# The fourth weight half interleaved with the x tiles at the layer boundaries, its low parts subtracted on GpSimd

## The chip, the cores and the metric

One core of one Trainium2 chip runs the program. The metric is the device time of one execution in microseconds (us), the median of several executions.

## The reference

A decoder trunk of two layers over 320 tokens (256 of a prompt, 8 times 8 samples), D_MODEL 1024, D_FF 2816, all in float32. Each sub-layer stands between two RMS norms:

```python
def trunk(x, p, bpool, bsc, bcf, pos0, P):
    h = x
    for i in range(DEPTH):
        f = swiglu(rmsnorm(h, P['g_f1_pre'][i]), P['w_f1_gate'][i], P['w_f1_up'][i], P['w_f1_down'][i])
        h = h + 0.5 * rmsnorm(f, P['g_f1_post'][i])
        mo, a1, a2, a3 = mixer(rmsnorm(h, P['g_mix_pre'][i]), bpool[i], bsc[i], bcf[i], pos0, P, i)
        h = h + rmsnorm(mo, P['g_mix_post'][i])
        f = swiglu(rmsnorm(h, P['g_f2_pre'][i]), P['w_f2_gate'][i], P['w_f2_up'][i], P['w_f2_down'][i])
        h = h + 0.5 * rmsnorm(f, P['g_f2_post'][i])
        gate = jax.nn.sigmoid(rmsnorm(h, P['g_ple_pre'][i]) @ P['w_ple_gate'][i])
        h = h + rmsnorm((p[i] @ P['w_ple_proj'][i]) * gate, P['g_ple_post'][i])
    return rmsnorm(h, P["g_final"]), jnp.stack(npool), jnp.stack(nsc), jnp.stack(ncf)
```

The mixer is one input projection, three branches (causal pooling, a short convolution, a convolution of 31 taps with a layer norm), their gates and an output projection.

## The kernel before

Tokens lie along the free axis: `h` and every activation is 8 tiles of 128 features by 320 tokens. A float32 operand is split in two, a high part rounded to fp32r and a low part, the difference, and a product is three matmuls of 128x320: high by high, high by low, low by high (`products`, L467 to L469). Weights come in pairs of 4 halves; a half is 128x1024 (128x1408 in the down projections) and makes one tile of 128 outputs. For each half ScalarE copies `raw` to `w_hi_sb` (L832), and VectorE subtracts, `w_lo_sb` = `raw` - `w_hi_sb` (L1172). SyncE loads the next pair into `raw` once the low parts are made (`w_lo`).

Every engine has its own program, written out by hand; each runs in its order and waits on semaphores. The places of this change are the boundaries, where a sub-layer's output is normed and added to `h` and the next sub-layer's x is made of it. Boundary 0 stands behind the first FFN (its first pair is `glu`), 1 behind the mixer (`f2_up`), 2 behind the second FFN (`pg`), 3 behind the embedding of layer 0 (`f1_up` of layer 1). At each:

- TensorE sums the squares over the features (L571, L580), ScalarE takes the root (L845), VectorE the reciprocal (L1190), TensorE spreads it over the partitions (L594). It fills some waits with matmuls whose result nobody reads (`keep_warm`, L563).
- VectorE then makes 8 tiles of `h`: `step` (L1217) multiplies by the spread row, which is in PSUM, and `new_h` (L1222, at boundary 3 L1205) adds to `h` in SBUF. The first high tile of x is VectorE's too (L1257, `x_hi` tile 0); tiles 1 to 7 are ScalarE's (L895).
- The low tiles of x are shared out: odd ones VectorE (`x_low`, L1232), even ones GpSimd (`boundary_x`, L1637), for which ScalarE makes a scaled copy of `h` (L879).
- TensorE's `first_pair` (L492 on) goes tile by tile over x with three of the four halves: six products with the high tile, as soon as it is there (L505, L506), three with the low tile (L509). Then come the 24 products of the fourth half (`products`), whose low part VectorE makes at the end of the tiles (`split(*nxt, 3)`).

At boundary 2 the last products of an input projection (`project`) are kept by VectorE and ScalarE (`keep_product`) on the way, and GpSimd adds squares as well (L1643). At the end of the program five chunks of y are multiplied by a row and a gain and stored; GpSimd makes part of two of them (L1805), VectorE the other three (L1606).

Of the kernel before, what the change touches and what calls it, by code (L numbers as in the profile page):

```python
# [110 lines left out]
def trunk(nc, x, par, side, early, w_proj, g_rows, streams, y, states):  # L111
    with ExitStack() as ctx:
# [68 lines left out]
        PROJ_BANKS = (0, 1, 2, 4, 5, 6, 3, 2)  # L181
        PROJ_DVE = 3
        PROJ_ACT = DT - EARLY - PROJ_DVE

# [168 lines left out]
        G_ROW = [hist[:, (2 if c is None else c) * CW:(3 if c is None else c + 1) * CW] for _, c in CHUNKS]  # L353
        HG = [bg[:, :, :].rearrange("p k t -> p (k t)")[:, 0:CW], cc[:, :, :].rearrange("p k t -> p (k t)")[:, 0:CW]]
        SQ_OUT = win[:, :, :].rearrange("p k w -> p (k w)")[:, 0:CW]
        SQ_OUT_DVE = cc[:, :, :].rearrange("p k t -> p (k t)")[:, CW:2 * CW]
# [16 lines left out]

        POOL_X = (0, 2, 4, 6)
        win_flat = win[:, :, :].rearrange("p k w -> p (k w)")
        SCALED_H = {0: pmf[:, :], 2: pmf[:, :], 4: win_flat[:, 0:T], 6: win_flat[:, T:2 * T]}

# [7 lines left out]
        def _(sp):  # L385
# [66 lines left out]
            sp.dma_start(hist[:, 0:3 * CW], g_rows).then_inc(rows_in, 16)  # L452
            for n, i in enumerate((2, 3, 4)):
                sp.wait_ge(y_dve, n + 1)
                sp.dma_start(y[:, i * CW:(i + 1) * CW], HT[i]).then_inc(stored, 16)
# [4 lines left out]
        def _(pe):  # L460
            WARM_SIG, WARM_ROOT, WARM_X = 6, 3, 9
            WARM_FIRST, WARM_SECOND = 12, 2
# [28 lines left out]

            def first_pair(L, ph, xl, new_hi):  # L492

                def wait_hi(k):
# [31 lines left out]
                wait_half(L, ph, 0, 3)
                if ph == "pg":
# [37 lines left out]
            def sums(L, name):  # L565

                n = WT if name == "ln" else DT
                tailed = name in TAILED
                pe.wait_ge(summed, v_sq(L, name, n - 1))
                for t in range(3):  # L570
                    mm = pe.matmul(ps[:, STATB, t:t + 1], ssq[:, t * P:(t + 1) * P], ones[:, 0:1], start=t == 0,  # L571
                                   stop=not tailed, skip_group_check=True)
                if tailed:

                    if name == "post4":
                        keep_warm(WARM_ROOT)
                    pe.wait_ge(squared, v_sq(L, name, n - 1))
                    for t in range(3):
                        n = min(P, T - t * P)
                        mm = pe.matmul(ps[0:n, STATB, t:t + 1], sq[:, 1, t * P:t * P + n], ones[:, 0:1], start=False,  # L580
                                       stop=True, skip_group_check=True)
                mm.then_inc(stat_full, 1)
# [132 lines left out]
            for L in range(DEPTH):  # L715
# [109 lines left out]
        def _(act):  # L825
# [37 lines left out]
            def last_output(src, L, name, m, par, gain, nxt):  # L863

                square(src, L, name, m, par)
                act.activation(f[:, m, :], src, ACT.Copy, scale=cur[:, COL[gain] + m:COL[gain] + m + 1]).then_inc(f_out, 1)
                finish_root(L, name)
                split(*nxt, 3)

# [5 lines left out]
            def scaled(L, n, m, gain):  # L875

                if m == 2:
                    act.wait_ge(x_lo_pool, v_pool_x(L, n, 0))
                act.activation(SCALED_H[m], h[:, m, :], ACT.Copy,  # L879
                               scale=cur[:, COL[gain] + m:COL[gain] + m + 1]).then_inc(gh_ready, 1)  # L880

            def chase(L, n, pre, gain):

                act.wait_ge(h_ready, L * 4 * DT + n * DT + 1)
                scaled(L, n, 0, gain)
                if n == 1:
                    keep_product(L, 1)
                if n == 2:
                    keep_product(L, DT - 2)
                for m in range(1, DT + 1):  # L890
# [276 lines left out]
        def _(dve):  # L1167
# [39 lines left out]
            def boundary(L, n, b, post, pre, gain, nxt):  # L1207
# [28 lines left out]
                if n == 2:  # L1236
                    keep_product(L, EARLY)
                    keep_product(L, EARLY + 1)
                if n == 3:
# [4 lines left out]
                if n == 2:  # L1244
                    keep_product(L, EARLY + 2)
                if n == 3:
# [11 lines left out]
                step(1)  # L1258
                new_h(1)
                for i in range(2, DT):  # L1260
                    step(i)
# [341 lines left out]
            dve.wait_ge(rows_in, 16)  # L1603
            for i in (2, 3, 4):
                b = CHUNKS[i][0]
                dve.scalar_tensor_tensor(HT[i], HT[i], rinv[:, b:b + 1], G_ROW[i], ALU.mult, ALU.mult).then_inc(y_dve, 1)  # L1606

        @block.gpsimd
        def _(pool):  # L1610
# [5 lines left out]
            def hidden(L, ph, which, pair):  # L1616

                for g in range(2):
# [11 lines left out]
                    pool.tensor_tensor(lo, gb[:, g:g + 1, :], hi.bitcast(F32), ALU.subtract).then_inc(mid_ready, 1)  # L1630

            def boundary_x(L, n):
                for m in POOL_X:
                    wait_alone(gh_ready, v_pool_x(L, n, m))
                    if m == 0:
                        wait_alone(x0_hi, L * 4 + n + 1)
                    pool.tensor_tensor(x_lo[:, m, :], SCALED_H[m], x_hi[:, m, :].bitcast(F32), ALU.subtract).then_inc(x_lo_pool, 1)  # L1637
                    if n == 2 and m:
                        i = m // 2
# [67 lines left out]
            for L in range(DEPTH):  # L1707
                tap_of_3 = iter(range(1, CK))
                with pool.Fori(0, PAIRS["f1_up"]) as i:
                    hidden(L, "f1_up", 0, i)  # L1710

                wait_alone(step_t, L * 4 * DT + 1)

# [70 lines left out]
                for t in (1, 3):  # L1784
                    pool.wait_ge(yc_hi, L * WT + 2 + t // 2 + 1)
                    pool.tensor_tensor(y1_lo[:, t, :], cc[:, t, :], y1_hi[:, t, :].bitcast(F32), ALU.subtract).then_inc(yc_odd, 1)
                add_branch(2)
                boundary_x(L, 1)
                with pool.Fori(0, PAIRS["f2_up"]) as i:
                    hidden(L, "f2_up", 1, i)  # L1790
                boundary_x(L, 2)
                if L + 1 < DEPTH:
                    boundary_x(L, 3)
            wait_alone(h_ready, LAST * 4 * DT + 3 * DT)
# [7 lines left out]
            wait_alone(rows_in, 16)  # L1802
            for i in range(2):
                pool.wait_ge(h_new, i + 1)
# [114 lines left out]
```

## Time and profile before

| | before |
|---|---|
| median of 3 executions | 1549.3 us (1548.51 to 1550.12) |
| the profiled execution | 1549.52 us |
| its span | 1547.5 us |
| TensorE busy | 1530.3 us (99%) |
| VectorE busy | 1038.2 us (67%) |
| ScalarE busy | 717.9 us (46%) |
| GpSimd busy | 652.3 us (42%) |

The span is that of the profile, all times below are counted from its start, and 2.0 us of the execution's time lie around it. A row of the timeline is: start in us, duration in us, engine, line, operation, output<-inputs, shape, count, and in brackets the idle time of the engine before it with what ended it. PE is TensorE, DVE VectorE, ACT ScalarE, POOL GpSimd.

### The profile page before, as it was taken

Reading aid. Unit: us, or ns where it says so; the run is one execution under the profiler, and the core shown is the slowest. Engines: PE = TensorE matmul, PEld = TensorE weight load, DVE = VectorE, ACT = ScalarE, POOL = GpSimd, SP = SyncE. Lnnn points to the kernel's source line nnn.
Section 4 is the critical chain, followed back from the end, with each engine's and each line's share of the span. In section 5 each row is a group of like instructions: output and inputs, shape, how many; then the busy total and the mean of one; then the engine's idle time right before and its main releaser. Section 6 shows DMA issues by size and latency. Waiting matters only on the chain.

```text
span 1547.5 us, 27988 instructions
## 1 busy us (share of the span) xinstructions
PE 1530.3 (99%) x10370; PEld 1521.0 (98%) x10370; DVE 1038.2 (67%) x1577; ACT 717.9 (46%) x1064; POOL 652.3 (42%) x693
## 2 busy tenths in 40 slices
PE   9999999999999999999999999999999999999997
PEld 9999999999999999999999999999999999999997
DVE  7555437999886755634885554389998876555356
ACT  6333335445466433433663333355455654334346
POOL 3755203499321555500147551045973317554011
PEclk9999999999999999999999999999999999999998
DMA  6444432444443544532334454334444335445422
GB/s 221 163 160 173 180 129 82 164 144 157 163 148 110 186 162 137 209 141 102 125 129 161 145 193 169 119 109 141 160 163 137 132 125 191 157 140 204 143 73 82
DMA packets 53208, 229.29 MB, mean 148 GB/s; under 512 B 3856, under 2 KB 3984, under 8 KB 49040
## 3 DMA queue, kind: packets, MB, share of 16 engines
q1 hardware_dynamic: 52560, 226.07, 42.6%
q10 hardware_dynamic: 576, 2.26, 0.4%
q8 instruction: 45, 0.74, 0.2%
q14 instruction: 27, 0.22, 0.0%
HBM read 225.27 MB, written 3.04 MB: 148 GB/s over the span
## 4 chain that ended last, share of the span: by engine, by line
PE 95%; DVE 3%; issue 1%; ACT 1%; POOL 0%; DVEq 0%; POOLq 0%; ACTq 0%
PE ps L467 29%; PE ps L469 29%; PE ps L468 29%; PE ps L509 1%; PE ps L505 1%; PE ps L506 1%; DVE h L1222 1%; DVE ga L1217 0%; DVE w_lo_sb L1172 0%; PE ps L541 0%; POOL x_lo L1637 0%; PE ps L646 0%; PE ps L587 0%; PE ps L571 0%; PE ps L647 0%
## 5 line engine op out<-in xcount | busy, mean ns | idle before, releaser
L1172 DVE TENSOR_TENSOR w_lo_sb<-raw,w_hi_sb 128x1024 fp32r<-128x1024 f32 (+1 forms) x388 | 552.9, 1426 | 227.5 <-ACT w_hi_sb L832 227.0
L467 PE MATMUL ps<-x_hi,w_hi_sb 128*128 128x320 f32 x2232 | 693.3, 311 | 1.7 <-DVE w_lo_sb L1172 1.7
L832 ACT ACTIVATE w_hi_sb<-raw 128x1024 fp32r<-128x1024 f32 (+1 forms) x388 | 429.1, 1111 | 564.6 <-PE ps L469 477.5
L469 PE MATMUL ps<-x_hi,w_lo_sb 128*128 128x320 f32 x2232 | 689.6, 309 | 0.0
L468 PE MATMUL ps<-x_lo,w_hi_sb 128*128 128x320 f32 x2232 | 689.6, 309 | 0.0
L467 PEld LDWEIGHTS ps<-x_hi,w_hi_sb 128*128 128x128 f32 x2232 | 419.0, 188 | 4.0 <-DVE w_lo_sb L1172 2.5
L468 PEld LDWEIGHTS ps<-x_lo,w_hi_sb 128*128 128x128 f32 x2232 | 419.0, 188 | 0.8
L469 PEld LDWEIGHTS ps<-x_hi,w_lo_sb 128*128 128x128 f32 x2232 | 419.0, 188 | 0.0
L467 PE MATMUL ps<-mid_hi,w_hi_sb 128*128 128x320 f32 x704 | 217.4, 309 | 0.0
L468 PE MATMUL ps<-mid_lo,w_hi_sb 128*128 128x320 f32 x704 | 217.4, 309 | 0.0
L469 PE MATMUL ps<-mid_hi,w_lo_sb 128*128 128x320 f32 x704 | 217.4, 309 | 0.0
L1637 POOL TENSOR_TENSOR x_lo<-pmf,x_hi 128x320 fp32r<-128x320 f32 x14 | 14.4, 1027 | 404.0 <-ACT pmf L879 251.5
L1622 POOL TENSOR_TENSOR gb<-ga,gb 128x320 f32<-128x320 f32 x88 | 79.9, 908 | 213.9 <-DVE gb L1299 213.8
L1625 POOL TENSOR_TENSOR gb<-gb,sg 128x320 f32<-128x320 f32 x88 | 146.2, 1661 | 15.6 <-POOL gb L1622 12.6
L1299 DVE TENSOR_TENSOR ga<-ps,rb 128x320 f32<-128x320 f32 x168 | 81.5, 486 | 95.9 <-PE ps L469 68.1
L467 PEld LDWEIGHTS ps<-mid_hi,w_hi_sb 128*128 128x128 f32 x704 | 132.2, 188 | 0.0
L469 PEld LDWEIGHTS ps<-mid_hi,w_lo_sb 128*128 128x128 f32 x704 | 132.2, 188 | 0.0
L468 PEld LDWEIGHTS ps<-mid_lo,w_hi_sb 128*128 128x128 f32 x704 | 132.2, 188 | 0.0
L1372 DVE SCALAR_TENSOR_TENSOR ps<-cbuf,cur,ps 128x256 f32<-128x256 f32 x348 | 108.1, 378 | 0.0
L1299 DVE TENSOR_TENSOR gb<-ps,rb 128x320 f32<-128x320 f32 x104 | 50.7, 487 | 55.5 <-PE ps L469 55.4
L1630 POOL TENSOR_TENSOR mid_lo<-gb,mid_hi 128x320 f32 x88 | 81.6, 927 | 14.7 <-POOL mid_hi L1628 14.7
L837 ACT ACTIVATE sq<-ps 128x320 f32<-128x320 f32 x48 | 21.0, 437 | 113.8 <-PE ps L469 113.8
(223 smaller groups left out, 1642.8 us busy)
## 6 DMA issues: line engine op xcount, KB each, us to landing
raw<-in_w_f_up SPq DMA_DIRECT2D x86, 1024.0 KB, 5.2
raw<-in_w_f_dn SPq DMA_DIRECT2D x32, 1408.0 KB, 6.0
raw<-in_w_gate SPq DMA_DIRECT2D x24, 1024.0 KB, 5.2
raw<-in_w_out SPq DMA_DIRECT2D x12, 1024.0 KB, 5.3
raw<-in_w_glu SPq DMA_DIRECT2D x8, 1024.0 KB, 5.2
raw<-in_w_short SPq DMA_DIRECT2D x8, 1024.0 KB, 5.3
raw<-in_w_wo SPq DMA_DIRECT2D x8, 1024.0 KB, 5.3
raw<-in_w_pg SPq DMA_DIRECT2D x8, 1024.0 KB, 5.3
```

The source lines that it names most:

```text
L467: pe.matmul(out, whi, rhs_hi, start=start, stop=False, skip_group_check=True)
L468: pe.matmul(out, whi, rhs_lo, start=False, stop=False, skip_group_check=True)
L469: return pe.matmul(out, wlo, rhs_hi, start=False, stop=stop, skip_group_check=True)
L505: pe.matmul(out, w_hi_sb[:, j, w], x_hi[:, k, :], start=k == 0, stop=False, skip_group_check=True)
L832: act.activation(w_hi_sb[:, j, 0:n], raw[:, j, 0:n], ACT.Copy).then_inc(w_hi, 1)
L837: act.activation(sq[:, par, :], src, ACT.Square).then_inc(squared, 1)
L1172: dve.tensor_tensor(w_lo_sb[:, j, 0:n], raw[:, j, 0:n], w_hi_sb[:, j, 0:n].bitcast(F32), ALU.subtract).then_inc(w_lo, 1)
L1299: dve.tensor_tensor(out, ps[:, bank, 0:T], rb[:, :], ALU.mult).then_inc(moved, 1)
L1372: dve.scalar_tensor_tensor(dst, src, cur[:, c:c + 1], before, ALU.mult, ALU.add).then_inc(tap, 1)
L1622: pool.tensor_tensor(gb[:, g, :], ga[:, g, :], gb[:, g, :], ALU.mult).then_inc(swi, 1)
L1625: pool.tensor_tensor(gb[:, g, :], gb[:, g, :], sg[:, g, :], ALU.mult).then_inc(swi, 1)
L1630: pool.tensor_tensor(lo, gb[:, g:g + 1, :], hi.bitcast(F32), ALU.subtract).then_inc(mid_ready, 1)
```

## The change

1. At boundaries 0, 1 and 3 (`FOUR`) the fourth half's three products of tile k stand in the loop over the tiles, behind the low products of tile k, and not behind the loop. At boundary 1 the first of them waits for the PSUM bank.
2. At these boundaries the low part of the fourth half is made by GpSimd, in two instructions of 128x512 (`fourth_half`), as soon as ScalarE has made the high part. VectorE's `split(*nxt, 3)` goes; VectorE passes the semaphore on behind its last `x_low`.
3. At all boundaries the low tile 0 of x moves from GpSimd (and ScalarE's scaled copy) to VectorE, behind `new_h(1)`.
4. At boundary 2 the fourth half is split early: on ScalarE ahead of the last output, on VectorE ahead of the reciprocal; one of the kept projections moves from VectorE to ScalarE.
5. At boundary 3 there are more matmuls that nobody reads: 10 for 6 and 6 for 3.
6. At the end GpSimd multiplies four chunks by the gain, not two, and VectorE's order of the last three is 2, 4, 3.

```diff
-        PROJ_DVE = 3
+        PROJ_DVE = 2
...
+        HG += [gate[:, :, :].rearrange("p k t -> p (k t)")[:, n * CW:(n + 1) * CW] for n in range(2)]
...
-        POOL_X = (0, 2, 4, 6)
+        POOL_X = (2, 4, 6)
...
+        FOUR = (0, 1, 3)
...
-            WARM_SIG, WARM_ROOT, WARM_X = 6, 3, 9
+            WARM_SIG, WARM_ROOT, WARM_X, WARM_SQ = 10, 3, 9, 6
...
             def first_pair(L, ph, xl, new_hi):
+                n, at, _ = new_hi
...
                         mm = with_lo(j, k)
                         if k == DT - 1:
                             mm.then_inc(halves_done, 1)
+                    if n in FOUR:
+                        if k in (0, DT // 2):
+                            pe.wait_ge(pool_w, v_pool_w(at, n, k // (DT // 2)))
+                        if k == 0 and n == 1:
+                            pe.wait_ge(f_out, v_f(at, 1, DT - 1))
+                        mm = products(ps[:, FIRST_BANKS[3], 0:T], 3, k * P, x_hi[:, k, :], x_lo[:, k, :], k == 0, k == DT - 1)
+                        if k == DT - 1:
+                            mm.then_inc(halves_done, 1)
+                if n in FOUR:
+                    return
                 wait_half(L, ph, 0, 3)
...
                     if name == "post4":
-                        keep_warm(WARM_ROOT)
+                        keep_warm(WARM_SQ)
...
                 square(src, L, name, m, par)
+                if name == "post3":
+                    split(*nxt, 3)
                 act.activation(f[:, m, :], src, ACT.Copy, scale=cur[:, COL[gain] + m:COL[gain] + m + 1]).then_inc(f_out, 1)
                 finish_root(L, name)
-                split(*nxt, 3)
+                if name != "post3":
+                    split(*nxt, 3)
...
                 if n == 2:
                     keep_product(L, EARLY)
-                    keep_product(L, EARLY + 1)
+                    split(*nxt, 3)
                 if n == 3:
                     split(*nxt, 1)
                 invert(L, post)
...
                 if n == 2:
-                    keep_product(L, EARLY + 2)
+                    keep_product(L, EARLY + 1)
...
                 step(1)
                 new_h(1)
+                x_low(0)
                 for i in range(2, DT):
                     step(i)
                     new_h(i)
                     if i - 1 not in POOL_X:
                         x_low(i - 1)
                 x_low(DT - 1)
-                split(*nxt, 3)
+                if n in FOUR:
+                    dve.wait_ge(pool_w, v_pool_w(L, n, 1))
+                    dve.sem_inc(w_lo, 1)
...
-            for i in (2, 3, 4):
+            for i in (2, 4, 3):
                 b = CHUNKS[i][0]
-                dve.scalar_tensor_tensor(HT[i], HT[i], rinv[:, b:b + 1], G_ROW[i], ALU.mult, ALU.mult).then_inc(y_dve, 1)
+                if i < len(HG):
+                    dve.wait_ge(hg_ready, i + 1)
+                    dve.tensor_scalar(HT[i], HG[i], rinv[:, b:b + 1], None, ALU.mult).then_inc(y_dve, 1)
+                else:
+                    dve.scalar_tensor_tensor(HT[i], HT[i], rinv[:, b:b + 1], G_ROW[i], ALU.mult, ALU.mult).then_inc(y_dve, 1)
...
+            def fourth_half(L, n, ph, of):
+                wait_alone(w_hi, v_half(of, ph, 0, 3))
+                for p in (0, 1):
+                    cols = slice(p * (DT // 2) * P, (p + 1) * (DT // 2) * P)
+                    pool.tensor_tensor(w_lo_sb[:, 3, cols], raw[:, 3, cols], w_hi_sb[:, 3, cols].bitcast(F32), ALU.subtract).then_inc(pool_w, 1)
...
+                fourth_half(L, 0, "glu", L)
                 wait_alone(step_t, L * 4 * DT + 1)
                 boundary_x(L, 0)
...
+                fourth_half(L, 1, "f2_up", L)
                 boundary_x(L, 1)
...
                 if L + 1 < DEPTH:
+                    fourth_half(L, 3, "f1_up", L + 1)
                     boundary_x(L, 3)
...
-            for i in range(2):
+            for i in range(4):
                 pool.wait_ge(h_new, i + 1)
                 pool.tensor_tensor(HG[i], HT[i], G_ROW[i], ALU.mult).then_inc(hg_ready, 1)
```

How the instructions stand, at boundary 0 of layer 0. GpSimd's program behind the last hidden tile of the first FFN, before and then in the changed kernel (lines are those of each kernel; `w_lo_sb<-raw,w_hi_sb` is the subtraction of weights, `x_lo` that of x):

```order
L1630 TENSOR_TENSOR mid_lo<-gb,mid_hi 128x320
L1709 REGISTER_ALU
L1709 COMPARE_AND_BRANCH
L1637 TENSOR_TENSOR x_lo<-pmf,x_hi 128x320 [waits step_t,gh_ready,x0_hi]
L1637 TENSOR_TENSOR x_lo<-pmf,x_hi 128x320 [waits gh_ready]
L1637 TENSOR_TENSOR x_lo<-win,x_hi 128x320 [waits gh_ready] x2
```

```order
L1659 TENSOR_TENSOR mid_lo<-gb,mid_hi 128x320
L1743 REGISTER_ALU
L1743 COMPARE_AND_BRANCH
L1666 TENSOR_TENSOR w_lo_sb<-raw,w_hi_sb 128x512 [waits w_hi]
L1666 TENSOR_TENSOR w_lo_sb<-raw,w_hi_sb 128x512
L1671 TENSOR_TENSOR x_lo<-pmf,x_hi 128x320 [waits step_t,gh_ready]
L1671 TENSOR_TENSOR x_lo<-win,x_hi 128x320 [waits gh_ready] x2
```

Two subtractions of 512 columns stand where the low tile 0 of x stood, and wait for ScalarE's high part alone.

VectorE's program at the same boundary from the reciprocal on, before and then changed (`ga<-f,ps` is `step`, `h<-h,ga` is `new_h`):

```order
L1190 RECIPROCAL rinv<-root 128x3 [waits root_ready]
L1217 TENSOR_TENSOR ga<-f,ps 128x320 [waits f_out,bc_full]
L1222 TENSOR_TENSOR h<-h,ga 128x320 [waits step_t]
L1257 TENSOR_SCALAR x_hi<-h,cur 128x320 [waits h_ready]
L1217 TENSOR_TENSOR ga<-f,ps 128x320
L1222 TENSOR_TENSOR h<-h,ga 128x320 [waits step_t]
L1217 TENSOR_TENSOR gb<-f,ps 128x320
L1222 TENSOR_TENSOR h<-h,gb 128x320 [waits step_t]
L1232 SCALAR_TENSOR_TENSOR x_lo<-h,cur,x_hi 128x320 [waits xhi_ready]
```

```order
L1211 RECIPROCAL rinv<-root 128x3 [waits root_ready]
L1238 TENSOR_TENSOR ga<-f,ps 128x320 [waits f_out,bc_full]
L1243 TENSOR_TENSOR h<-h,ga 128x320 [waits step_t]
L1278 TENSOR_SCALAR x_hi<-h,cur 128x320 [waits h_ready]
L1238 TENSOR_TENSOR ga<-f,ps 128x320
L1243 TENSOR_TENSOR h<-h,ga 128x320 [waits step_t]
L1253 SCALAR_TENSOR_TENSOR x_lo<-h,cur,x_hi 128x320 [waits x0_hi]
L1238 TENSOR_TENSOR gb<-f,ps 128x320
L1243 TENSOR_TENSOR h<-h,gb 128x320 [waits step_t]
```

One `x_low` has come in behind the second `new_h`.

TensorE's program at the same boundary, the last products of tile 0 and the first of tile 1, before and then changed:

```order
L506 MATMUL ps<-x_hi,w_lo_sb 128x320
L509 MATMUL ps<-x_lo,w_hi_sb 128x320 [waits x_lo_pool]
L509 MATMUL ps<-x_lo,w_hi_sb 128x320 x2
L505 MATMUL ps<-x_hi,w_hi_sb 128x320 [waits xhi_ready]
L506 MATMUL ps<-x_hi,w_lo_sb 128x320
```

```order
L515 MATMUL ps<-x_hi,w_lo_sb 128x320
L518 MATMUL ps<-x_lo,w_hi_sb 128x320 [waits x_ready]
L518 MATMUL ps<-x_lo,w_hi_sb 128x320 x2
L475 MATMUL ps<-x_hi,w_hi_sb 128x320 [waits pool_w]
L476 MATMUL ps<-x_lo,w_hi_sb 128x320
L477 MATMUL ps<-x_hi,w_lo_sb 128x320
L514 MATMUL ps<-x_hi,w_hi_sb 128x320 [waits xhi_ready]
```

Three products of the fourth half stand between two tiles, and the low tile 0 is waited for on VectorE's semaphore.

## Rows read from the trace of the kernel before

**Rows 1.** The page, part 1: busy us, share, instructions
```profile
PE 1530.3 (99%) x10370; PEld 1521.0 (98%) x10370; DVE 1038.2 (67%) x1577; ACT 717.9 (46%) x1064; POOL 652.3 (42%) x693
```

**Rows 2.** Timeline of TensorE at boundary 0 of layer 0
```profile
245.60 0.39 PE L505 MATMUL ps<-x_hi,w_hi_sb 128*128 128x320 f32 x1 [0.65 <-DVE x_hi L1257]
...
247.16 0.70 PE L509 MATMUL ps<-x_lo,w_hi_sb 128*128 128x320 f32 x3 [0.44 <-POOL x_lo L1637]
...
248.58 0.60 PE L509 MATMUL ps<-x_lo,w_hi_sb 128*128 128x320 f32 x3
...
249.90 0.60 PE L509 MATMUL ps<-x_lo,w_hi_sb 128*128 128x320 f32 x3
```

**Rows 3.** Timeline of ScalarE, VectorE and GpSimd at the same boundary
```profile
243.08 1.05 ACT L832 ACTIVATE w_hi_sb<-raw 128x1024 fp32r<-128x1024 f32 x1
...
244.54 0.49 DVE L1222 TENSOR_TENSOR h<-h,ga 128x320 f32<-128x320 f32 x1
...
245.07 0.39 DVE L1257 TENSOR_SCALAR x_hi<-h,cur 128x320 fp32r<-128x320 f32 x1
...
245.88 0.50 DVE L1222 TENSOR_TENSOR h<-h,ga 128x320 f32<-128x320 f32 x1
245.90 1.20 POOL L1637 TENSOR_TENSOR x_lo<-pmf,x_hi 128x320 fp32r<-128x320 f32 x1 [76.24 <-DVE ga L1217]
...
247.38 0.54 DVE L1232 SCALAR_TENSOR_TENSOR x_lo<-h,cur,x_hi 128x320 fp32r<-128x320 f32 x1
```

**Rows 4.** Timeline of GpSimd and VectorE at boundary 2 of layer 0
```profile
737.30 1.13 POOL L1643 TENSOR_TENSOR bg<-bg 128x320 f32<-128x320 f32 x1
737.61 1.17 DVE L1232 SCALAR_TENSOR_TENSOR x_lo<-h,cur,x_hi 128x320 fp32r<-128x320 f32 x1
```

**Rows 5.** By source (durations ns min/median/max), and a timeline behind boundary 0
```profile
L1805 POOL TENSOR_TENSOR bg<-cbuf,hist x1: 1270/1270/1270, 1536.8 to 1536.8; 128x512 f32<-128x512 f32 x1
...
L1183 DVE COPY ssq<-bg x5: 321/322/508, 256.3 to 1269.9; 128x320 f32<-128x320 f32 x5
...
255.24 1.38 POOL L1720 COPY cbuf<-hist 128x240 f32<-128x240 f32 x1
256.30 0.51 DVE L1183 COPY ssq<-bg 128x320 f32<-128x320 f32 x1
```

**Rows 6.** Timeline of ScalarE, VectorE and TensorE at boundary 1 of layer 0
```profile
491.28 1.05 ACT L832 ACTIVATE w_hi_sb<-raw 128x1024 fp32r<-128x1024 f32 x1
...
493.12 0.49 DVE L1222 TENSOR_TENSOR h<-h,ga 128x320 f32<-128x320 f32 x1
...
495.74 0.73 PE L509 MATMUL ps<-x_lo,w_hi_sb 128*128 128x320 f32 x3 [0.45 <-POOL x_lo L1637]
```

**Rows 7.** Boundary 3: timeline, then windows (us, busy of PE, PEld, DVE, ACT, POOL, clock, DMA)
```profile
766.06 0.83 PE L571 MATMUL ps<-ones,ssq 128*128 128x1 f32 x6 [0.58 <-DVE ssq L1186]
...
768.93 1.05 ACT L832 ACTIVATE w_hi_sb<-raw 128x1024 fp32r<-128x1024 f32 x1
769.16 1.20 DVE L1172 TENSOR_TENSOR w_lo_sb<-raw,w_hi_sb 128x1024 fp32r<-128x1024 f32 x1
...
774.69 0.47 PE L505 MATMUL ps<-x_hi,w_hi_sb 128*128 128x320 f32 x1
...
768.00:770.00 2.00, 2.00 (x11) 1.93 (x12) 1.84 (x3) 1.23 (x3) 0.00 (x0) 0.58 0.04 8
...
774.00:776.00 2.00, 2.00 (x12) 2.00 (x11) 1.93 (x5) 1.94 (x5) 0.12 (x1) 0.72 0.00 0
```

**Rows 8.** Timeline of TensorE at boundary 2, the fourth half's first product, layers 0 and 1
```profile
745.74 0.42 PE L467 MATMUL ps<-x_hi,w_hi_sb 128*128 128x320 f32 x1 [0.30 <-DVE w_lo_sb L1172]
...
1511.30 0.41 PE L467 MATMUL ps<-x_hi,w_hi_sb 128*128 128x320 f32 x1 [0.70 <-DVE w_lo_sb L1172]
```

**Rows 9.** Timeline of GpSimd and VectorE at the end of the program
```profile
1538.04 1.27 POOL L1805 TENSOR_TENSOR cc<-cbuf,hist 128x512 f32<-128x512 f32 x1
...
1539.40 0.69 DVE L1600 SCALAR_TENSOR_TENSOR cc<-abuf 128x512 f32<-128x512 f32 x1
```

More of the change, by code:

```diff
@@ L232, in trunk @@
         pool_sq = sem("pool_sq")
+        pool_w = sem("pool_w")
         x_lo_pool = sem("x_lo_pool")
@@ L372, in tokens_of, with v_pool_w @@
             return t[:, 4 * c + m, b * P:(b + 1) * P]
-        POOL_X = (0, 2, 4, 6)
+        POOL_X = (2, 4, 6)
         win_flat = win[:, :, :].rearrange("p k w -> p (k w)")
-        SCALED_H = {0: pmf[:, :], 2: pmf[:, :], 4: win_flat[:, 0:T], 6: win_flat[:, T:2 * T]}
+        SCALED_H = {2: pmf[:, :], 4: win_flat[:, 0:T], 6: win_flat[:, T:2 * T]}
+        FOUR = (0, 1, 3)
+        def v_pool_w(L, n, piece):
+            return (L * len(FOUR) + FOUR.index(n)) * 2 + piece + 1
         def v_pool_x(L, n, m):
@@ L452, in _ @@
             sp.dma_start(hist[:, 0:3 * CW], g_rows).then_inc(rows_in, 16)
-            for n, i in enumerate((2, 3, 4)):
+            for n, i in enumerate((2, 4, 3)):
                 sp.wait_ge(y_dve, n + 1)
@@ L811, in _ @@
                 pe.wait_ge(proj_dve, L * PROJ_DVE + PROJ_DVE)
+                pe.wait_ge(proj_act, L * PROJ_ACT + 1)
                 first_pair(L, "pg", v_x(L, "b3", -1), (2, L, "b3"))
@@ L875, in scaled @@
             def scaled(L, n, m, gain):
-                if m == 2:
-                    act.wait_ge(x_lo_pool, v_pool_x(L, n, 0))
                 act.activation(SCALED_H[m], h[:, m, :], ACT.Copy,
@@ L882, in chase @@
             def chase(L, n, pre, gain):
-                act.wait_ge(h_ready, L * 4 * DT + n * DT + 1)
-                scaled(L, n, 0, gain)
                 if n == 1:
@@ L888, in chase @@
                 if n == 2:
-                    keep_product(L, DT - 2)
+                    for q in range(EARLY + PROJ_DVE, DT - 1):
+                        keep_product(L, q)
                 for m in range(1, DT + 1):
@@ L1634, in boundary_x @@
                     wait_alone(gh_ready, v_pool_x(L, n, m))
-                    if m == 0:
-                        wait_alone(x0_hi, L * 4 + n + 1)
                     pool.tensor_tensor(x_lo[:, m, :], SCALED_H[m], x_hi[:, m, :].bitcast(F32), ALU.subtract).then_inc(x_lo_pool, 1)
-                    if n == 2 and m:
+                    if n == 2:
                         i = m // 2
```

## The prediction

> **What bounds the kernel now.** I read the page's busy shares first. TensorE works for 1530.3 of 1547.5 us in 10370 matmuls [rows 1]. The change takes no product away and adds seven 128x320 matmuls that nobody reads, so it can gain or lose only where TensorE stands still or runs at the lower clock. I looked for such places in TensorE's timeline: the seven boundaries (0, 1 and 2 in both layers, 3 in layer 0) and the program's end. At boundary 0 the reader is to see two waits, for the high and then for the low tile 0 of x, and no other [rows 2]: from there the low products come every 1.32 us (248.58, 249.90), which is nine products of 0.147 us. So a boundary costs what its tile 0 costs, and later tiles are in time. Then I read what the other engines do up to tile 0 [rows 3]: ScalarE ends the fourth half's high part at 243.08 + 1.05 = 244.13; VectorE's `new_h(0)` starts at 244.54, `x_hi(0)` ends at 245.46, `new_h(1)` at 246.38; GpSimd's low tile 0 ends at 247.10, and TensorE takes it at 247.16. Last I looked for places where GpSimd and VectorE work at once. At boundary 2 a GpSimd addition runs from 737.30 to 738.43, and an `x_low` that started at 737.61 ends at 738.78, after 1.17 us [rows 4], where the same instruction took 0.54 alone [rows 3]. It ended 0.35 us behind the GpSimd instruction: it had waited for it. It goes the other way too: the GpSimd `x_lo` at 245.90 came 0.02 us behind a `new_h` and ended 0.72 us after it [rows 3]. The two engines take turns, a whole instruction at a time, when both read SBUF operands.
>
> **The change, part by part.** The sum is made against the profiled execution's 1549.5 us (span 1547.5 and 2.0 around it), 0.2 above the median of the runs shown.
>
> *Low weights on GpSimd, boundary 0.* Two instructions of 128x512 are added where GpSimd was idle. One of that shape takes 1.27 us [rows 5]. They wait for the high part alone, ready at 244.13, and I let the first start at 244.3 (an estimate: a wait's delay). It ends at 245.57, and `new_h(0)`, issued at 244.54, waits for it: it ends 0.35 later, at 245.92, not at 245.03. The second piece is queued behind `new_h(0)`. From the 0.72 us that 320 columns took behind a `new_h`, 512 columns end 0.72 x 512/320 = 1.15 us behind it, at 247.07. `x_hi(0)`, issued in between, has one SBUF operand. The nearest row for that is a VectorE copy with one operand: 0.51 us beside a GpSimd copy that ended at 256.62, where the median is 0.32; it ended at 256.81, 0.19 behind [rows 5]. So I take `x_hi(0)` to wait as well and to end at 247.26 (before: 245.46). From there to `new_h(1)`'s end it was 0.92 us, and the new `x_low(0)` adds about 0.5: low tile 0 at 248.68. TensorE's six high products start 0.14 behind `x_hi(0)` [rows 2, 3], at 247.40, and end after 0.88, so the low tile ends last. Low products at 248.7 instead of 247.16: **+1.55 us**. Twice (layer 1 repeats it): +3.1. The bound below is no holding at all: `x_low(0)` then ends at 246.38 + 0.54 = 246.92, a gain of 0.2 each time.
>
> *Boundary 1.* The high part ends at 492.33, `new_h(0)` is issued at 493.12 [rows 6]. First piece 492.5 to 493.77, `new_h(0)` to 494.12, second piece to 495.27, `x_hi(0)` to 495.46, low tile 0 after another 1.42 at 496.88; TensorE took it at 495.74. **+1.15**, twice: +2.3. Without holding: a gain of 0.3 each.
>
> *Boundary 3.* The high part ends at 769.98, VectorE's own subtraction of weights at 770.36 [rows 7]. The first piece comes behind that and ends near 771.5, `new_h(0)` at 771.85, the second piece at 773.0, `x_hi(0)` at 773.2, low tile 0 at 774.6. Its three low products take 0.44, so tile 1 starts at 775.1, apart from the fourth half's products, which are only moved; before, it started at 774.69: +0.4 at the full clock. But TensorE ran at half clock here: the granted share of 0.58 in 768 to 770 and 0.72 in 774 to 776 puts the fall at 768.3 and the rise at 775.1 [rows 7]. The extra matmuls fill the wait of 0.58 at 766.06 [rows 7] and a like one behind it, at no cost, since TensorE waits there for VectorE. That could keep the clock up and save 1.4 us if nothing else changed (nine products of tile 0 at full clock, 1.3, with a little at either end). But the held `x_hi(0)` opens a new standstill from about 770.3 to 773.3, longer than the two that are filled. I take **+1.0**, between -1.4 (clock up, no holding) and +3 (some 20 products more at half clock, 0.147 lost on each).
>
> *What the fourth half in the loop gives.* A tile now covers 12 products, 1.76 us, and not 1.32: later tiles have more time. But they were not late before [rows 2], and the fourth half did not wait at boundaries 0, 1 and 3. Nothing, then. VectorE's saved subtraction of 1.2 us lies behind the last tile, where 3.5 us of the fourth half's 24 products covered it; nothing either. Without that cover it would cost those 1.2 us each time.
>
> *Boundary 2.* The fourth half's first product waited 0.30 and 0.70 us for its low weights [rows 8]. Split ahead of the root, where VectorE waits for the root, it no longer does. The wait for low tile 0 (0.45 at boundary 1 [rows 6], alike here) shrinks too, but tile 2 then comes late, since VectorE has an `x_low` more and still takes turns with GpSimd [rows 4]. I take **-0.9** for both layers; bounds 0 and -1.9 (both kinds of wait gone).
>
> *The end.* GpSimd's second chunk ends at 1539.31, and a third now starts there, just ahead of VectorE's squares at 1539.40, which read one SBUF tile twice [rows 9]. They would end near 1541.0 and not at 1540.09, and the last norm, the stores with it, comes 0.8 later; the last chunks then cost VectorE less. **+0.5**, between -0.3 and +0.8.
>
> Sum: 3.1 + 2.3 + 1.0 - 0.9 + 0.5 = +6.0, so 1555.5 us (0.4%).
>
> The Trainium skill, page "SBUF — State Buffer", section "Who interferes with whom", says that VectorE and GpSimd share one pair of ports under an exclusive lock, held for the whole instruction; that VectorE contends when it reads two SBUF inputs or runs in a two-port mode; and that `tensor_scalar`, the form of `x_hi(0)`, can run in one. By that rule the sum stays +6.0; were it true of two-input instructions alone, it would be +1.7 (first rival). The copy of [rows 5] agrees with the rule; no row shows an `x_hi(0)` beside GpSimd.
>
> **The rivals.**
> 1. *Only instructions with two SBUF operands are held.* Then `x_hi(0)` passes, `new_h(1)` waits for the second piece and ends 0.35 behind it: boundary 0 +0.8, boundary 1 +0.4, boundary 3 -0.3. Sum 1.6 + 0.8 - 0.3 - 0.9 + 0.5 = +1.7, 1551.2 us. For it: only `new_h` and `x_low` are seen held in many rows; against it: the copy. 0.17.
> 2. *The clock falls at boundary 0 as it did at boundary 3.* TensorE's idle time ahead of its first high product grows there from 0.65 us [rows 2] to about 2.4. Half clock lasted 6.8 us at boundary 3 [rows 7]; here most of that would lie over products, so about 2.5 us lost each time, twice: +5, 1560.5 us. Against it: the unread matmuls stand close ahead of that wait. 0.20.
> 3. *The other side: GpSimd works beside VectorE.* If the first piece ran without holding `new_h(0)`, boundaries 0 and 1 would gain 0.4 and 0.6, boundary 3 with its clock up 1.4, boundary 2 0.9: -3.3, 1546.2 us. It decides at the start of the first piece: behind `x_low(0)` it would hold nothing that tile 0 needs, since its first reader is the fourth half's first product. Against it: ScalarE has the high part ready 0.4 us ahead of `new_h(0)` [rows 3], and the rows on taking turns [rows 3, 4]. 0.08.
>
> The remainder, 0.55, is the forecast with its variants, 1553 to 1558.
>
> **How the numbers follow.** The likeliest case gives 1555.5 us. No change is what lies within 0.2% (3.1 us), about what a measurement of this kernel can tell: 1546.2 to 1552.4. Rival 1 falls there, and a sliver of rival 3 and of the forecast: 0.19. Faster is the rest of rival 3 with boundary 2's upper bound: 0.07. Slower: 0.74. The range leaves out rival 3 and half of each end: 1550.5 to 1561.
>
> **What would show it.** In the profile after: `new_h(0)` at boundaries 0 and 1 near 1.3 and 1.0 us, not 0.49; `x_hi(0)` over 1 us, not 0.39; TensorE's idle time before its first high product about 1.8 us longer at boundary 0; the two GpSimd pieces 1.3 and 1.5 us or so, the second with a wait in it; no wait for weights at boundary 2; the last square held to 1.6 us. I am wrong if `new_h(0)` stays at 0.49 beside a GpSimd piece, or if the pieces come behind `x_low(0)`.

## The result and the profile after

The changed kernel takes 1569.68 us (median of four, 1567.15 to 1571.88) against 1549.71 for the kernel before on the same chip: a ratio of 1.0128, 95% interval [1.0115, 1.0141]. The direction was forecast, the size was not: the prediction said 1555.5 and its range ended at 1561. The profiled execution is the fastest of the four, 1567.15 us with a span of 1564.0; it stands 17.6 us above the profiled one of before, 16.5 of it in the span.

The page of the changed kernel, part 1 and two groups of part 5 (line, engine, operation, tiles, count | busy us, mean ns of one | idle time before it and what ended most of it):

```profile
PE 1533.6 (98%) x10377; PEld 1522.4 (97%) x10377; DVE 1038.9 (66%) x1577; ACT 715.3 (46%) x1059; POOL 659.7 (42%) x698
...
L475 PE MATMUL ps<-x_hi,w_hi_sb 128*128 128x320 f32 x2232 | 694.1, 311 | 9.0 <-DVE w_lo_sb L1193 8.9
...
L1666 POOL TENSOR_TENSOR w_lo_sb<-raw,w_hi_sb 128x512 fp32r<-128x512 f32 x10 | 13.8, 1402 | 228.6 <-ACT w_hi_sb L852 228.6
```

TensorE is busy 3.3 us longer than in [rows 1]; the other 13 us of the longer span are idle. The waits of TensorE by who ended them (us in total, times, longest us) say where. Before:

```profile
PE ps L509 <- POOL x_lo L1637: 2.7, 6, 0.5
...
PE ps L467 <- DVE w_lo_sb L1172: 1.7, 3, 0.7
PE ps L505 <- DVE x_hi L1257: 1.3, 2, 0.7
```

After:

```profile
PE ps L514 <- DVE x_hi L1278: 10.0, 5, 2.5
PE ps L475 <- DVE w_lo_sb L1193: 8.9, 5, 1.8
...
PE ps L518 <- DVE x_lo L1253: 1.0, 5, 0.2
```

Two waits have come up, each at five places: the first high tile of x at boundaries 0, 1 and 3 (forecast), and low weights (not forecast: the three of before were at the start of the program and at boundary 2).

*The first wait.* Timeline of the changed kernel at boundary 0 of layer 0, the rows of four engines in order of time:

```profile
242.46 1.05 ACT L852 ACTIVATE w_hi_sb<-raw 128x1024 fp32r<-128x1024 f32 x1
...
243.68 2.74 POOL L1666 TENSOR_TENSOR w_lo_sb<-raw,w_hi_sb 128x512 fp32r<-128x512 f32 x2 [74.64 <-ACT w_hi_sb L852]
...
243.92 1.38 DVE L1243 TENSOR_TENSOR h<-h,ga 128x320 f32<-128x320 f32 x1
245.34 1.27 DVE L1278 TENSOR_SCALAR x_hi<-h,cur 128x320 fp32r<-128x320 f32 x1
...
246.75 0.60 PE L514 MATMUL ps<-x_hi,w_hi_sb 128*128 128x320 f32 x1 [2.42 <-DVE x_hi L1278]
247.16 0.47 PE L515 MATMUL ps<-x_hi,w_lo_sb 128*128 128x320 f32 x1
```

The two pieces start 0.17 us behind the high weights and end at 246.42. `new_h(0)` takes 1.38 us and not 0.49, `x_hi(0)` 1.27 and not 0.39 [rows 3], and ends 0.19 behind the second piece. TensorE's idle time is 2.42 and not 0.65 [rows 2].

*The second wait.* The same timeline at the end of the first pair:

```profile
261.34 0.60 PE L518 MATMUL ps<-x_lo,w_hi_sb 128*128 128x320 f32 x3
...
261.74 1.06 ACT L852 ACTIVATE w_hi_sb<-raw 128x1024 fp32r<-128x1024 f32 x1 [5.16 <-PE ps L518]
...
262.07 0.31 PE L477 MATMUL ps<-x_hi,w_lo_sb 128*128 128x320 f32 x1
...
262.83 1.23 DVE L1193 TENSOR_TENSOR w_lo_sb<-raw,w_hi_sb 128x1024 fp32r<-128x1024 f32 x1 [4.11 <-ACT w_hi_sb L852]
...
264.12 0.41 PE L475 MATMUL ps<-x_hi,w_hi_sb 128*128 128x320 f32 x1 [1.74 <-DVE w_lo_sb L1193]
```

`L475` at 264.12 is the first product of the *next* pair. Its half 0 can be split only when the first pair's half 0 has been multiplied for the last time, at the end of the loop (`L518`). Then ScalarE takes 1.06 and VectorE 1.23 us, while TensorE has three products left. In the kernel before it had the fourth half's 24 products, 3.5 us, and nothing waited. Products start 0.147 apart, so this costs 264.12 - 262.07 - 0.15 = 1.90 us; with the other four (1.99, 1.89, 1.89, 1.99) 9.66.

*The clock.* Windows (columns as in [rows 7]) at boundary 0 of layer 0, boundary 3, and boundary 0 of layer 1:

```profile
246.00:248.00 2.00, 1.25 (x5) 1.28 (x6) 1.97 (x5) 0.44 (x1) 0.42 (x1) 0.56 0.00 0
248.00:250.00 2.00, 2.00 (x10) 2.00 (x10) 1.93 (x5) 1.54 (x5) 0.00 (x0) 0.59 0.00 0
...
778.00:780.00 2.00, 0.09 (x1) 0.12 (x2) 1.97 (x3) 0.00 (x0) 1.59 (x2) 1.00 0.95 381
780.00:782.00 2.00, 1.77 (x11) 1.51 (x12) 1.93 (x5) 0.93 (x2) 0.00 (x0) 1.00 0.22 90
...
1022.00:1024.00 2.00, 2.00 (x9) 2.00 (x9) 1.97 (x5) 1.20 (x3) 0.00 (x0) 0.50 0.00 0
```

It falls to half (1.2 of 2.4 GHz) behind the wait at boundary 0 of both layers, where it was 1.00 before, and stays at 1.00 at boundary 3, where it fell before [rows 7].

Stage by stage, from one sum of squares (the first of L590, L571 before; the last sum, of the final norm, is L706, L687 before) to the next, us:

| stage from | before | after | difference |
|---|---|---|---|
| start to the first sum | 241.38 | 240.76 | -0.6 |
| boundary 0, layers 0 and 1 | 248.20, 248.32 | 252.70, 252.74 | +4.5, +4.4 |
| boundary 1, both | 240.01, 240.01 | 243.21, 243.21 | +3.2, +3.2 |
| boundary 2 (two sums), both | 36.47, 38.95 | 36.11, 38.18 | -0.4, -0.8 |
| boundary 3 | 240.36 | 242.76 | +2.4 |
| last sum to the end of the span | 13.80 | 14.33 | +0.5 |

### The profile page after: what moved, and what is told of

It is laid out like the page before. It is cut to its first block, busy times and chain, and to the rows that moved or that the text cites. A ratio compares the mean times of both kernels' runs of the same rounds, so it can differ in the third digit from the quotient of the medians.

```text
span 1564.0 us, 27995 instructions
## 1 busy us (share of the span) xinstructions
PE 1533.6 (98%) x10377; PEld 1522.4 (97%) x10377; DVE 1038.9 (66%) x1577; ACT 715.3 (46%) x1059; POOL 659.7 (42%) x698
## 4 chain that ended last, share of the span: by engine, by line
PE 94%; DVE 4%; DMA 1%; ACT 1%; issue 0%; SPq 0%; POOL 0%; DVEq 0%; ACTq 0%; POOLq 0%
PE ps L475 29%; PE ps L477 29%; PE ps L476 29%; PE ps L518 1%; PE ps L514 1%; PE ps L515 1%; DVE h L1243 1%; DVE w_lo_sb L1193 1%; DVE x_hi L1278 0%; DVE ga L1238 0%; DMA h<-in_x 0%; ACT w_hi_sb L852 0%; DVE x_lo L1253 0%; DMA raw<-in_w_f_up 0%; PE ps L590 0%
## 5 line engine op out<-in xcount | busy, mean ns | idle before, releaser
L1193 DVE TENSOR_TENSOR w_lo_sb<-raw,w_hi_sb 128x1024 fp32r<-128x1024 f32 (+1 forms) x383 | 544.3, 1422 | 244.5 <-ACT w_hi_sb L852 244.1
L475 PE MATMUL ps<-x_hi,w_hi_sb 128*128 128x320 f32 x2232 | 694.1, 311 | 9.0 <-DVE w_lo_sb L1193 8.9
L475 PEld LDWEIGHTS ps<-x_hi,w_hi_sb 128*128 128x128 f32 x2232 | 419.3, 188 | 12.4 <-DVE w_lo_sb L1193 6.4
L475 PE MATMUL ps<-mid_hi,w_hi_sb 128*128 128x320 f32 x704 | 217.4, 309 | 0.0
L475 PEld LDWEIGHTS ps<-mid_hi,w_hi_sb 128*128 128x128 f32 x704 | 132.2, 188 | 0.0
L1666 POOL TENSOR_TENSOR w_lo_sb<-raw,w_hi_sb 128x512 fp32r<-128x512 f32 x10 | 13.8, 1402 | 228.6 <-ACT w_hi_sb L852 228.6
L1671 POOL TENSOR_TENSOR x_lo<-pmf,x_hi 128x320 fp32r<-128x320 f32 x7 | 6.4, 908 | 177.9 <-ACT pmf L901 177.9
```

Of the source, the lines that this page charges most:

```text
L475: pe.matmul(out, whi, rhs_hi, start=start, stop=False, skip_group_check=True)
L1193: dve.tensor_tensor(w_lo_sb[:, j, 0:n], raw[:, j, 0:n], w_hi_sb[:, j, 0:n].bitcast(F32), ALU.subtract).then_inc(w_lo, 1)
```

## The experiments

The theory before the first runs was: two independent costs, VectorE held by GpSimd ahead of tile 0, and the lost cover of the next pair's first split. The rival was that these are one cost, GpSimd's low weights, however TensorE's products are arranged.

**1. The fourth half's products back behind the loop; GpSimd still makes its low weights.**

```diff
-                    if n in FOUR:
...
-                        mm = products(ps[:, FIRST_BANKS[3], 0:T], 3, k * P, x_hi[:, k, :], x_lo[:, k, :], k == 0, k == DT - 1)
...
                 if n in FOUR:
+                    for k in range(DT - 8, DT):
+                        fourth(k)
                     return
```

(`fourth(k)` is the fourth half's three products of tile k with their waits, and `DT` is 8.)

> The changed kernel with the fourth half's 24 products moved back behind the loop over the x tiles; GpSimd still makes its low weights ahead of tile 0. Theory 1 (lost cover): the waits of 1.73 to 1.83 us behind the first pair at the five boundaries go, because the 24 products again cover the next pair's first split on ScalarE and VectorE; the long idle time ahead of the first high product (2.4 us at boundary 0, 1.35 at boundary 1) stays. Time about 1560 to 1561 us, 9 below the changed kernel's 1569.7. Theory 2 (GpSimd's pieces also delay the splits behind the loop): the waits stay near 1.7, time about 1569.

Measured 1559.12 us (1558.66 to 1559.19), ratio 1.0061 [1.0044, 1.0078]: 10.5 less than the change. TensorE's waits:

```profile
PE ps L514 <- DVE x_hi L1284: 10.0, 5, 2.5
...
PE ps L475 <- DVE w_lo_sb L1199: 1.6, 1, 1.6
```

The five waits for the next pair's weights are gone (the one left is at the start of the program), those for the first high tile are all there. The two costs are separate, and the interleaving alone cost the 10.5. About 1.1 of it lies around the span (3.3 us in the median of the change's four executions, 2.2 here). In the profiled executions the five stages are 8.2 us shorter than with the change, 1.0 to 2.5 each. At boundary 1, where the clock stayed at 1.00 in both, it is 1.65 each time (243.21 against 241.56): the wait of 1.99 less some 0.3 that interleaving had given back, by covering a wait of 0.24 for the low tile 2 and another of 0.1.

**2. The products interleaved, but four tiles behind.**

```diff
-                    if n in FOUR:
+                    if n in FOUR and k >= 4:
+                        fourth(k - 4)
```

> The changed kernel with the fourth half's products four tiles behind: those of tile k-4 at tile k, the last four tiles' 12 products behind the loop. Theory 1 (lost cover): 12 products are 1.76 us, so each wait behind the pair shrinks from about 1.8 to 0.2 at most; time 1561 to 1562 us. Theory 2 (interleaving or GpSimd as such delays the next pair): waits near 1.7, time about 1569.

Measured 1562.98 us (1560.18 to 1564.45), 1.0081 [1.0064, 1.0098]. Of the wait behind the first pair only 0.13 to 0.23 us is left: 12 products cover nearly enough. It is slower than run 1 all the same. Of the 5.3 us between the two profiled spans, 2.1 lie ahead of the first sum, before any part of the change, and 2.3 in the two stages behind boundary 0, where the clock was at half for longer in layer 0 (0.50 in each window from 250 to 256, in run 1 only from 250 to 252) and fell in layer 1 too. The other three stages are 0.3 longer each. On balance interleaving bought nothing in either form.

**3. VectorE's low weights and the fourth half as before; the rest of the change stays.**

```diff
-                fourth_half(L, 0, "glu", L)
...
-                if n in FOUR:
-                    dve.wait_ge(pool_w, v_pool_w(L, n, 1))
-                    dve.sem_inc(w_lo, 1)
+                if n != 2:
+                    split(*nxt, 3)
```

> The changed kernel without the GpSimd pieces and with the fourth half behind the loop, its low weights made by VectorE behind the last x tile as before at boundaries 0, 1 and 3; the rest of the change stays (low tile 0 on VectorE, the early split at boundary 2, more unread matmuls, the end). Theory 1 (the pieces and the lost cover are the whole loss): faster than before, -1.1 at boundary 2, -0.2 to -0.3 at each of boundaries 0 and 1, -1 to -1.5 at boundary 3 with its clock at full, +0.5 at the end: 1546 to 1547 us. Theory 2 (low tile 0 on VectorE or the end costs too): 1549 us or more.

Measured 1549.15 us (1548.03 to 1552.17, ten runs), 1.0000 [0.9990, 1.0009]. So all 20 us belong to the parts undone here, but the gain expected of the rest did not come. At boundary 0 the low tile 0 is indeed earlier, and two tiles later GpSimd's low tile 2 is late instead (before, no gap there [rows 2]):

```profile
246.40 0.70 PE L518 MATMUL ps<-x_lo,w_hi_sb 128*128 128x320 f32 x3 [0.18 <-DVE x_lo L1243]
...
248.50 0.90 POOL L1659 TENSOR_TENSOR x_lo<-pmf,x_hi 128x320 fp32r<-128x320 f32 x1 [79.33 <-ACT pmf L891]
...
249.06 0.31 PE L515 MATMUL ps<-x_hi,w_lo_sb 128*128 128x320 f32 x1
249.44 0.72 PE L518 MATMUL ps<-x_lo,w_hi_sb 128*128 128x320 f32 x3
```

0.38 lie between the last two where 0.15 would do: the low tile 2 ends at 249.40, 8.52 us behind the sum of squares and not 8.20, since VectorE makes `x_low(0)` ahead of the `h` that it needs. The 0.26 us won at tile 0 (0.44 in [rows 2]) are given back at tile 2. By stages, boundary 2 gains 0.4 and 0.8 and boundary 3 0.6, the end loses 0.5 (0.7 from the last sum to the last product), and the stage behind boundary 0 of layer 0 loses 1.0, some of it in small waits of the mixer whose cause I did not follow.

**4. As 3, with GpSimd's two pieces added; VectorE makes the same low weights once more behind its last tile, so that only the taking of turns comes in (boundaries 1 and 3 as boundary 0 here).**

```diff
+                fourth_half(L, 0, "glu", L)
...
-                if n != 2:
+                if n in FOUR:
+                    dve.wait_ge(pool_w, v_pool_w(L, n, 1))
                     split(*nxt, 3)
```

> e3_vector with the two GpSimd pieces put back where the change has them; VectorE still makes the low weights behind the last x tile (after a wait for the pieces), so nothing waits for what GpSimd made ahead of tile 0. It prices the taking of turns alone. Theory 1: new_h(0) takes 1.3 to 1.4 us and x_hi(0) 1.2 to 1.3 at boundary 0, TensorE idles 2.4 us ahead of its first high product there and 1.35 at boundary 1; 7 to 10 us above e3_vector, the upper end if the clock falls at boundary 0 as well; no wait behind the first pair. Theory 2 (the interleaving is the whole loss): within 1 us of e3_vector.

Measured 1559.30 us (1558.28 to 1560.66), 1.0062 [1.0045, 1.0079], 10.1 more than 3. TensorE waits 2.41, 1.34, 2.47, 2.41 and 1.34 us for the first high tile; without the pieces it waited 0.65, nothing, 1.10, 0.65 and nothing. That is 7.6 of the 10.1; half clock behind four of the five waits is left to explain the rest. Its price shows at boundary 1, where the wait was 1.34 in both layers and the clock fell in layer 0 alone: the stage is 242.68 us there and 241.55 in layer 1, 1.1 less.

**5. Run 1 with 36 unread matmuls in place of 9 ahead of the first product at boundaries 0 and 3, so that TensorE works through the wait.**

```diff
-            WARM_SIG, WARM_ROOT, WARM_X, WARM_SQ = 10, 3, 9, 6
+            WARM_SIG, WARM_ROOT, WARM_X, WARM_SQ = 10, 3, 36, 6
```

> The kernel with the fourth half's products behind the loop and GpSimd's low weights, with 36 unread matmuls of 160 columns in place of 9 ahead of the first product at boundaries 0 and 3, so that TensorE works through most of the 2.4 us in which VectorE is held. Theory 1 (beside the wait itself, part of the cost is the clock, which fell to 0.50 behind that wait): the granted clock stays at 1.00 at boundaries 0 and 3, the wait for the first high tile is 0.3 to 0.6 us, and the time falls from 1559.1 to 1556 to 1558. Theory 2 (VectorE's pace sets the tiles behind it anyway, so half clock costs nothing): 1559 with the clock at 1.00.

Measured 1557.18 us (1556.62 to 1557.51), 1.0050 [1.0033, 1.0067], 1.9 less than run 1, with no overlap of the runs. A window of boundary 0 in run 1 (columns as in [rows 7]):

```profile
250.00:252.00 2.00, 2.00 (x9) 2.00 (x9) 1.93 (x6) 1.81 (x4) 0.63 (x1) 0.50 0.00 0
```

The same window here:

```profile
250.00:252.00 2.00, 1.92 (x13) 1.66 (x13) 1.93 (x5) 1.83 (x5) 0.90 (x1) 1.00 0.00 0
```

Thirteen matmul records and not nine in the same 2 us. The stages behind boundary 0 of layer 0 and boundary 3, where the clock fell in run 1, are 1.1 and 0.6 us shorter; boundary 0 of layer 1, where it had not fallen, is unchanged (250.29, in run 1 250.23). The clock is a cost of its own, some 2 of the 10 us; the wait is the other 8.

**6. Run 1 with eight pieces of 128x128 and not two of 128x512.**

```diff
-                for p in (0, 1):
-                    cols = slice(p * (DT // 2) * P, (p + 1) * (DT // 2) * P)
+                for p in range(DT):
+                    cols = slice(p * P, (p + 1) * P)
```

> The kernel with the fourth half's products behind the loop and GpSimd's low weights, with these made in eight instructions of 128x128 in place of two of 128x512. Theory 1 (an instruction waits for at most one of the other engine, so a shorter piece holds x_hi(0) for less): TensorE's wait for the first high tile falls from 2.42 us to about 1.4 at boundary 0 and from 1.34 to about 0.5 at boundary 1, and the time from 1559.1 to 1554 to 1557, part of the gain coming back as waits at tiles 1 to 4. Theory 2 (what counts is the sum of GpSimd's work beside VectorE's, however it is cut): waits for the first tile unchanged, 1558.5 to 1560.

Measured 1554.06 us (1552.69 to 1555.04), 1.0028 [1.0017, 1.0039], 5.1 less than run 1. Its timeline of VectorE and TensorE at boundary 0 of layer 0:

```profile
243.71 0.57 DVE L1248 TENSOR_TENSOR h<-h,ga 128x320 f32<-128x320 f32 x1
244.31 0.46 DVE L1283 TENSOR_SCALAR x_hi<-h,cur 128x320 fp32r<-128x320 f32 x1
...
244.92 0.39 PE L514 MATMUL ps<-x_hi,w_hi_sb 128*128 128x320 f32 x1 [0.80 <-DVE x_hi L1283]
...
246.57 0.70 PE L518 MATMUL ps<-x_lo,w_hi_sb 128*128 128x320 f32 x3 [0.55 <-DVE x_lo L1258]
```

The same weights, and `x_hi(0)` is held for 0.07 us in place of 0.88. What `x_hi(0)` pays is the rest of the one GpSimd instruction that is under way, not the sum of GpSimd's work. The half clock is gone too in the profiled execution (1.00 at all boundaries). But VectorE pays again at its next instructions: counted from the sum of squares, the low products of tiles 0, 1 and 2 come 0.25, 0.59 and 0.94 us later than before the change, and the stage stays 1.15 us longer. The five stages together stay 4.2 us longer, near the 4.5 by which the run is above the kernel before.

**7. Run 2 with GpSimd's two pieces between its own x tiles, behind low tiles 2 and 4.**

```diff
-                fourth_half(L, 0, "glu", L)
...
                     pool.tensor_tensor(x_lo[:, m, :], SCALED_H[m], x_hi[:, m, :].bitcast(F32), ALU.subtract).then_inc(x_lo_pool, 1)
+                    if n in FOUR and m < 6:
+                        fourth_half(L, n, {0: "glu", 1: "f2_up", 3: "f1_up"}[n], L + n // 3, (m // 4,))
```

> The kernel whose fourth half lags four tiles, with GpSimd's two pieces moved from ahead of the boundary to behind its low tiles 2 and 4. Theory 1 (tile 0 is free again, but VectorE, which is busy nearly all the time over these tiles, is held later, and TensorE waits at tiles 3 to 6 for part of it): the wait for the first high tile is back at 0.65 us at boundary 0 and none at boundary 1, waits of 0.5 to 1.5 us come up at later tiles, the clock stays up; 1551 to 1556 us. Theory 2 (only tile 0 is critical, later tiles have time): 1548 to 1550. Theory 3 (the place does not matter): 1559 to 1563.

Measured 1553.97 us (1553.04 to 1555.64), 1.0029 [1.0020, 1.0038]: 9.0 less than run 2. Its timeline of GpSimd, VectorE and TensorE at tile 3 of boundary 0:

```profile
249.49 1.54 POOL L1672 TENSOR_TENSOR w_lo_sb<-raw,w_hi_sb 128x512 fp32r<-128x512 f32 x1
...
249.80 1.58 DVE L1259 SCALAR_TENSOR_TENSOR x_lo<-h,cur,x_hi 128x320 fp32r<-128x320 f32 x1
...
251.44 0.70 PE L518 MATMUL ps<-x_lo,w_hi_sb 128*128 128x320 f32 x3 [0.27 <-DVE x_lo L1259]
```

VectorE is held for as long as ever (1.58 for 0.54 [rows 3]), but TensorE waits only 0.27 for it, since it has tile 2's low and tile 3's high products to do meanwhile. The waits of 0.5 to 1.5 us that I expected at later tiles did not come, and the clock, expected to stay up, fell at boundary 3 as before. The total landed in the expected range all the same: each of the five stages is 0.8 to 1.2 us above before, in waits of 0.3 or less.

**8. Run 3 with the end of the program as before** (two chunks on GpSimd, order 2, 3, 4).

> The kernel with VectorE's low weights, with the end of the program as before on top (GpSimd multiplies two chunks by the gain, VectorE's order is 2, 3, 4). Theory 1 (the end as changed costs about 0.5 to 0.7 us, since the last squares wait for GpSimd's third chunk): 1548.5 us, 0.6 below its parent's 1549.15; last matmul group with a wait of 0.4 or less ahead of it on VectorE's squares. Theory 2 (the end is worth nothing, the stage's 0.7 was the run's): 1549.2, no difference from its parent.

Measured 1549.14 us (1547.84 to 1551.35, 11 runs), 0.9996 [0.9987, 1.0005]. From the last sum of squares to the last product it takes 6.73 us in place of 7.46, as expected; the median, beside 1549.15, shows nothing of it. At 0.05% the runs cannot tell.

**9. The kernel before with two parts of the change alone: the early split at boundary 2 (part 4) and the unread matmuls at boundary 3 (part 5).**

```diff
-        PROJ_DVE = 3
+        PROJ_DVE = 2
...
+                if name == "post3":
+                    split(*nxt, 3)
...
-                        keep_warm(WARM_ROOT)
+                        keep_warm(WARM_SQ)
```

> The kernel before with two parts of the change alone: the early split of the fourth half at boundary 2 with one kept projection moved, and the additional unread matmuls at boundary 3. Theory 1 (these two parts pay what the stages with VectorE's low weights showed: 0.4 and 0.8 us at boundary 2 of the two layers, 0.6 at boundary 3): 1547.6 us, 1.8 below before; no wait ahead of the fourth half's first product at boundary 2, clock at 1.00 through boundary 3. Theory 2 (the gain at boundary 2 came from low tile 0 on VectorE, which is not in this kernel): 1548.8, with the wait of 0.45 us for low tile 0 at boundary 2 still there.

Measured 1547.31 us (1546.86 to 1548.29, 11 runs), 0.9984 [0.9975, 0.9993]: the fastest version, 2.3 below the 1549.60 of the kernel before beside it. Boundary 2's stages are shorter by 0.6 and 1.0 us, boundary 3's by 0.4. The first product of boundary 2 now waits for a kept projection, and the wait for the low tile 0 is down from 0.45 us to 0.16 (734.17 - 733.86 - 0.15):

```profile
733.05 0.38 PE L505 MATMUL ps<-x_hi,w_hi_sb 128*128 128x320 f32 x1 [0.32 <-ACT gate L877]
...
733.86 0.31 PE L506 MATMUL ps<-x_hi,w_lo_sb 128*128 128x320 f32 x1
734.17 0.70 PE L509 MATMUL ps<-x_lo,w_hi_sb 128*128 128x320 f32 x3
```

At boundary 3 the clock holds (windows, as in [rows 7]):

```profile
768.00:770.00 2.00, 1.44 (x12) 1.28 (x12) 1.93 (x3) 0.61 (x1) 0.00 (x0) 1.00 0.29 57
770.00:772.00 2.00, 1.35 (x7) 1.12 (x8) 1.96 (x4) 0.56 (x1) 0.87 (x1) 1.00 1.00 397
```

## Why the prediction was right in direction and wrong in size

**The step that failed** is "What the fourth half in the loop gives". It said that VectorE's subtraction of 1.2 us "lies behind the last tile, where 3.5 us of the fourth half's 24 products covered it; nothing either. Without that cover it would cost those 1.2 us each time." The change takes just that cover away, by moving the 24 products into the loop, and I booked it at nothing. I asked only what the moved VectorE work needed, and it was moved as well. I did not ask what *else* ran under the 24 products: ScalarE's and VectorE's split of the next pair's half 0, 1.06 + 1.23 us, which cannot start before the loop ends. Three products cover 0.44 of it, and 1.90 to 1.99 stay, handovers included, five times: 9.7 of the 16.5 us. Run 1 gives the cover back and 10.5 us with it. The same step's "nothing" for the longer tiles was also off, though by little: with `x_low(0)` on VectorE the low tile 2 is late (run 3), and the longer tiles cover that, for some 0.3 us at boundary 1 (run 1).

**Held VectorE: right, nearly to the number.** The forecast let `x_hi(0)` end 3.13 us behind the high part's end; it did so at 246.61 - 243.51 = 3.10. TensorE's first high product was to be 1.8 us later; from the sum of squares to that product it is 5.99 us (246.75 - 240.76) where it was 4.22 (245.60 - 241.38 [rows 2]). Boundary 1: +1.15 each forecast; the stage's 3.20 less 1.99 behind the first pair is +1.21. The long wait goes without the pieces (run 3), comes back with them (run 4) and shrinks when they are cut (run 6): it is their doing. The Trainium skill, page "SBUF — State Buffer", section "Who interferes with whom", says that the two engines share a pair of ports under an exclusive lock for a whole instruction, and that a `tensor_scalar` can need it in its two-port modes. The 1.27 us of `x_hi(0)` agrees with that, and run 6 with the whole instruction as the unit of the lock.

**The clock: the second term that was off, and both ways.** At boundary 0 I left it at 1.00. The stage's 4.5 less 1.9 is +2.6, where +1.55 was forecast: about 1 us each time for half clock. Run 1 shows the price directly: its stage behind boundary 0 is 3.16 us above before in layer 0, where the clock fell, and 1.91 in layer 1, where it did not. That is my second rival's mechanism, at less than half its price of 2.5. At boundary 3 the clock stayed up: 2.40 - 1.89 = +0.5 against +1.0.

**Boundary 2** gained 1.13 us in both layers (-0.9 forecast), with no wait for weights. Run 9 shows that its gain does not need low tile 0 on VectorE, which runs 3 and 8 could not turn into time; without that part boundary 2 gains 1.66. **The end** cost 0.53 (+0.5 forecast).

So the terms on record, +6.0, measured +7.5 (8.06 at boundaries 0, 1 and 3 less the first-pair waits, -1.13, +0.53), the missing term is +9.7, and the start is 0.6 shorter: 16.5. (The medians differ by 20, since the other three executions of the changed kernel have spans of 1565.5 to 1568.4 and the time around the span grew by about 1 us.) **The other rivals:** the first fell with `x_hi(0)` at 1.27; the third with `new_h(0)` at 1.38. The range was too narrow because it varied the terms that I had, and no case had the cover gone.

## What to carry to other kernels

Before work is moved off the end of a loop, list everything that runs beneath it, the next stage's preparation too: it needs the buffers that the loop frees last. An engine that takes turns with another can cost each instruction of the other the rest of one of its own, so cut its work small, or put it where the reader has work in hand. And measure the parts of a change apart: two of these six gain 2.3 us, within a whole that loses 20.

## What was not expected of the hardware

- The clock does not follow from the length of one wait. Behind 2.42 us it fell at boundary 0, behind 2.47 at boundary 3 of the same execution it did not; in run 1 it fell at boundary 3 and at boundary 0 of layer 0, and not at that of layer 1; in run 4 it fell behind 1.34 at boundary 1 of layer 0, and not at that of layer 1. What else decides is open.
- The time around the span is 2.0 to 2.2 us in the 30 runs of the kernel before beside runs 6 to 9, and in the 11 of run 9. In the four of the changed kernel it is 3.2, 3.5, 2.2 and 3.6, in run 7 up to 4.1 and in run 3 up to 4.5. The cause is open; about 1 us of the 20 lies there.
